# A hybrid diffusion backbone on one core: two projection units placed inside the retention, and another order of the first products after a norm

**Profile.** One profiled execution on the slowest core, in us unless ns is written; L12 is line 12 of the kernel. 1 busy time (PEld: TensorE's weight loads), 2 busy tenths in 40 slices (PEclk: granted clock), 3 DMA queues, 4 the chain that ended last, 5 costly groups with the idle time before them and its releaser, 6 DMA issues.

```text
span 2158.7 us, 26576 instructions
## 1 busy us (share of the span) xinstructions
PE 2137.7 (99%) x10627; PEld 1807.1 (84%) x10627; DVE 1405.5 (65%) x1913; ACT 787.6 (36%) x1143; POOL 0.2 (0%) x4
## 2 busy tenths in 40 slices
PE   9999999999999999999999999999999999999998
PEld 7888888987888888888888888888889888888887
DVE  5677777547588773477777767733335568777765
ACT  4322222444322222242222233222223455556654
POOL 0000000000000000000000000000000000000000
PEclk9999999999999999999999999999999999999999
DMA  9655555431455543345555544433333537765663
GB/s 278 198 165 174 159 167 162 125 100 33 134 160 162 176 148 99 95 131 172 165 171 159 168 128 147 136 98 95 90 98 108 138 87 204 206 183 159 195 187 136
DMA packets 450911, 318.17 MB, mean 147 GB/s; under 512 B 10446, under 2 KB 425062, under 8 KB 450406
## 3 DMA queue, kind: packets, MB, share of 16 engines
q1 hardware_dynamic: 428988, 243.43, 38.8%
q10 hardware_dynamic: 21800, 73.03, 10.6%
HBM read 312.23 MB, written 1.05 MB: 145 GB/s over the span
## 4 chain that ended last, share of the span: by engine, by line
PE 92%; DVE 4%; ACT 2%; issue 1%; DMA 0%; DVEq 0%; ACTq 0%
PE bank L586 22%; PE bank L588 22%; PE bank L587 22%; PE bank L584 9%; PE bank L585 4%; PE bank L866 2%; PE bank L899 1%; DVE LO L1423 1%; PE bank L653 1%; PE bank L654 1%; PE bank L655 1%; ACT HI L995 1%; PE bank L622 1%; PE bank L771 1%; ACT G L1281 1%
## 5 line engine op out<-in xcount | busy, mean ns | idle before, releaser
L1423 DVE TENSOR_TENSOR LO<-RAW,HI 128x1024 fp32r<-128x1024 f32 (+1 forms) x432 | 521.7, 1208 | 415.4 <-ACT HI L995 415.2
L995 ACT ACTIVATE HI<-RAW 128x1024 fp32r<-128x1024 f32 (+1 forms) x432 | 449.4, 1042 | 508.4 <-PE bank L588 468.9
L586 PE MATMUL bank<-Y,HI 128*128 128x512 f32 (+1 forms) x1504 | 573.8, 382 | 0.0
L588 PE MATMUL bank<-Y,LO 128*128 128x512 f32 (+1 forms) x1504 | 571.7, 380 | 0.0
L587 PE MATMUL bank<-Y,HI 128*128 128x512 f32 (+1 forms) x1504 | 571.6, 380 | 0.0
L586 PEld LDWEIGHTS bank<-Y,HI 128*128 128x128 f32 x1504 | 282.9, 188 | 53.9 <-issue 0.7
L587 PEld LDWEIGHTS bank<-Y,HI 128*128 128x128 f32 x1504 | 282.9, 188 | 53.5 <-issue 0.2
L588 PEld LDWEIGHTS bank<-Y,LO 128*128 128x128 f32 x1504 | 282.8, 188 | 53.5
L1434 DVE SCALAR_TENSOR_TENSOR MODACC<-MODRAW,SC,MODACC 128x1024 f32<-128x1024 f32 x224 | 277.2, 1279 | 0.4
L584 PE MATMUL bank<-Y,HI 128*128 128x512 f32 x704 | 247.9, 397 | 0.0
L586 PE MATMUL bank<-Z,HI 128*128 128x512 f32 (+1 forms) x594 | 217.9, 367 | 0.0
(11 more groups left out here) (253 smaller groups left out, 2286.1 us busy)
## 6 DMA issues: line engine op xcount, KB each, us to landing
RAW<-in_ffn_w_up_dram SPq DMA_DIRECT2D x176, 512.0 KB, 4.0
MODRAW<-in_w_mod_dram ACTq DMA_DIRECT2D x128, 512.0 KB, 3.8
RAW<-in_w_in_dram SPq DMA_DIRECT2D x128, 512.0 KB, 4.1
RAW<-in_ffn_w_down_dram SPq DMA_DIRECT2D x70, 512.0 KB, 4.1
RAW<-in_ffn_w_down_dram SPq DMA_DIRECT2D x24, 384.0 KB, 3.9
WM<-in_w_mod_dram SPq DMA_DIRECT2D x16, 512.0 KB, 8.3
RAW<-in_w_ret_out_dram SPq DMA_DIRECT2D x16, 512.0 KB, 4.6
RAW<-in_w_conv_out_dram SPq DMA_DIRECT2D x16, 512.0 KB, 4.3
```

The source lines that it names most:

```text
L586: mm(bank, hi, X[:, k, 0, cols], start=first, stop=False)
L588: return mm(bank, lo, X[:, k, 0, cols], start=False, stop=end)
L995: A(weights(v, 0), raw_weights(v), ACT.Copy).then_inc(hi_done, 1)
L1423: V_.tensor_tensor(weights(v, 1), raw_weights(v), weights(v, 0).bitcast(F32), ALU.subtract).then_inc(lo_done, 1)
```

**Timings so far.**

| what | value |
|---|---|
| time, median of 3 | 2161.32 us (2160.72 to 2162.72) |
| profiled execution | 2160.44 us, span 2158.7 us |
| PE busy | 2137.7 us (99%) |
| DVE busy | 1405.5 us (65%) |
| ACT busy | 787.6 us (36%) |
| granted TensorE clock | 0.999 of full speed |
| PE busy, end of down and first units, 391 to 408 | 16.27 of 17.00 us |
| the same in 1281 to 1298 and in 1646 to 1663 | 16.28 and 16.26 of 17.00 us |
| PE busy, end of out and first units, 916 to 932 | 13.00 of 16.00 us |
| PE busy, ret of layer 0, 490 to 496 and 496 to 527 | 5.50 of 6.00 and 29.31 of 31.00 us |
| PE busy, ret of layer 1, 1729 to 1737 and 1737 to 1762 | 7.08 of 8.00 and 23.24 of 25.00 us |

**Computes.**

```python
for l in range(DEPTH):
    x   = x   + 0.5 * gate * swiglu(modulated_norm(x), w_up, w_down)      # same for ctx
    y   = modulated_norm(x)
    k, v, q, g, cb, cc, cx, gr, gc = split(y @ w_in[l])
    o   = head_rmsnorm(bidir_retention(rope(q), rope(k), v, log_decay))   # 4 heads
    ret = (silu(g) * o) @ w_ret_out
    cnv = (cb * short_conv(cc * cx, conv_w)) @ w_conv_out
    x   = x + gate * ((sigmoid(gr) * ret + sigmoid(gc) * cnv) @ w_out)
    x   = x + 0.5 * gate * swiglu(modulated_norm(x), w_up, w_down)
return rmsnorm(x)
```

**Change tried.** In ret, one g unit (both layers) is placed between the sums of squares of heads 2 and 3, and in layer 1 another between the scores of head 1 and the outputs of head 0; the g stage then starts with the units that are left. In layer 0 the third score tile of head 1 goes to bank 3 instead of bank 0. In the wide layer, g and conv use eight banks instead of four, and DVE and ACT drain g unit 0 and split the units u+3 and u+4 inside ret. At a norm, the third unit takes its turn with the first two in the second half, and after out from the third block on in the first half too; after down, the second half's sum of squares is asked for in the middle of the third unit. The third unit's split is moved within or behind the norm's first half.

```diff
@@ -219,15 +219,20 @@
+            small = s.T == NX
+            after.early, after.acc = 2 if small else 1, []
             def scores(h):
                 for t in range(s.nP):
-                    s.sc[h, t] = p.acc(4 + 2 * (h % 2) + t if t < 2 else 0)
+                    s.sc[h, t] = p.acc(4 + 2 * (h % 2) + t if t < 2 else 3 * (h == 1))
...
             scores(1)
+            if small:
+                after.acc.append(p.acc(0))
             outputs(0)
@@ -237,12 +242,16 @@
             s.hs[2] = p.acc(3)
+            after.acc.append(p.acc(2 if small else 0))
             s.hs[3] = p.acc(3)
-        elif s.kind in ("g", "conv", "gates"):
+        elif s.kind == "g":
+            for c in range(s.early, s.n):
+                s.acc.append(p.acc((0, 2, 1, 3, 4, 5, 6, 7)[c] if s.wide else c % 4))
+        elif s.kind in ("conv", "gates"):
             s.acc = []
                 totals(s.u + c, 1)
-                s.acc.append(p.acc(c % 4))
+                s.acc.append(p.acc(c % (8 if s.wide and s.kind == "conv" else 4)))
         elif s.rows:
@@ -608,42 +617,55 @@
-            def first_pair(s, h, cols, end, between=None):
-                for cc in range(2):
-                    if h == 0:
+            def first_products(s, h, cols, k, units):
+                y = KT * s.halves[h]
+                pe.wait_ge(yhi_done, y + k + 1)
+                for cc in units:
+                    for w in (HI, LO):
+                        mm(B[cc][:, cols], w[(s.u + cc) % SLOTS][:, k * P:(k + 1) * P], Y[:, k, 0, cols],
+                           start=(k == 0 and w is HI), stop=False)
+                pe.wait_ge(ylo_done, y + k + 1)
+                for cc in units:
+                    ins = mm(B[cc][:, cols], HI[(s.u + cc) % SLOTS][:, k * P:(k + 1) * P], Y[:, k, 1, cols],
+                             start=False, stop=(k == KT - 1))
+                    if h == 1 and k == KT - 1:
+                        ins.then_inc(unit_done, 1)
+            def first_four(s, after_out, between):
...
+                def late(cc, h, cols, ks):
+                    if h == 0 and 0 in ks:
                         bank_wait(pe, s.acc[cc])
-                pe.wait_ge(lo_done, s.u + 2)
-                y = KT * s.halves[h]
-                for k in range(KT):
-                    pe.wait_ge(yhi_done, y + k + 1)
-                    for cc in range(2):
-                        for w in (HI, LO):
-                            mm(B[cc][:, cols], w[(s.u + cc) % SLOTS][:, k * P:(k + 1) * P], Y[:, k, 0, cols],
-                               start=(k == 0 and w is HI), stop=False)
-                    pe.wait_ge(ylo_done, y + k + 1)
-                    for cc in range(2):
-                        ins = mm(B[cc][:, cols], HI[(s.u + cc) % SLOTS][:, k * P:(k + 1) * P], Y[:, k, 1, cols],
-                                 start=False, stop=(k == KT - 1))
-                        if end and k == KT - 1:
-                            ins.then_inc(unit_done, 1)
-                if between:
-                    between()
-            def first_four(s, between=None):
+                        pe.wait_ge(lo_done, s.u + cc + 1)
+                    for k in ks:
+                        ins = block_mm(B[cc][:, cols], s.u + cc, k, Y, k, cols, k == 0, k == KT - 1)
+                    if h == 1:
+                        ins.then_inc(unit_done, 1)
                 for cc in range(4):
                     mod_total(s.u + cc)
-                for h, cols in enumerate(HCOLS):
-                    first_pair(s, h, cols, h == 1, between if h == 0 else None)
-                    for cc in (2, 3):
-                        if h == 0:
-                            bank_wait(pe, s.acc[cc])
-                        pe.wait_ge(lo_done, s.u + cc + 1)
-                        for k in range(KT):
-                            ins = block_mm(B[cc][:, cols], s.u + cc, k, Y, k, cols, k == 0, k == KT - 1)
-                        if h == 1:
-                            ins.then_inc(unit_done, 1)
+                for cc in range(2):
+                    bank_wait(pe, s.acc[cc])
+                pe.wait_ge(lo_done, s.u + 2)
+                left, right = HCOLS
+                if after_out:
+                    for k in range(2):
+                        first_products(s, 0, left, k, (0, 1))
+                    late(2, 0, left, range(2))
+                    for k in range(2, KT):
+                        first_products(s, 0, left, k, (0, 1, 2))
+                    between()
+                else:
+                    for k in range(KT):
+                        first_products(s, 0, left, k, (0, 1))
+                    late(2, 0, left, range(4))
+                    between()
+                    late(2, 0, left, range(4, KT))
+                late(3, 0, left, range(KT))
+                for k in range(KT):
+                    first_products(s, 1, right, k, (0, 1, 2))
+                late(3, 1, right, range(KT))
@@ -846,7 +868,7 @@
                             sumsq(s.ss_acc[1], before.sq[KT - 1, 1], last_add(before, 1), HCOLS[1])
-                        first_four(s, between)
+                        first_four(s, before.kind == "out", between)
                     for cc in range(4, s.n):
@@ -915,8 +937,11 @@
+                    g = follows(s)
                     scores(0)
                     scores(1)
+                    if small:
+                        unit(g, 0, g.acc[0], Y)
                     outputs(0)
@@ -926,9 +951,10 @@
                     head_sumsq(2)
+                    unit(g, g.early - 1, g.acc[g.early - 1], Y)
                     head_sumsq(3)
                 elif s.kind in ("g", "conv"):
-                    for cc in range(s.n):
+                    for cc in range(s.early if s.kind == "g" else 0, s.n):
                         unit(s, cc, s.acc[cc], Y)
@@ -1240,10 +1266,10 @@
                     root(nx, 0)
-                    split_upto(nx.u + 1)
-                    y_hi(nx, 0, range(0, 3))
+                    split_upto(nx.u + s.split)
+                    y_hi(nx, 0, range(0, 5))
                     split_upto(nx.u + 2)
-                    y_hi(nx, 0, range(3, KT))
+                    y_hi(nx, 0, range(5, KT))
                     for n in range(tail, KT):
@@ -1306,11 +1332,18 @@
                           ).then_inc(drained[b], 1)
+                    g = follows(s)
+                    if g.wide:
+                        upper_half(g, 0, TMP[:, g.o % 2, HALF:2 * HALF])
                     head_out(0)
                     head_root(0)
+                    if g.wide:
+                        split_upto(g.u + 3)
                     head_out(2)
                     head_root(1)
+                    if g.wide:
+                        split_upto(g.u + 4)
                     head_out(3)
@@ -1321,8 +1354,8 @@
                                 act.wait_ge(gate_done, s.gt + cc - 1)
-                            upper_half(s, cc, TMP[:, o % 2, HALF:2 * HALF])
                             if cc:
+                                upper_half(s, cc, TMP[:, o % 2, HALF:2 * HALF])
                                 operand_hi(s, o - 1, R, product=s.pr + cc)
@@ -1801,7 +1834,9 @@
                         reciprocal(nx, h)
-                        norm(nx, h, {1: nx.u + 1, 4: nx.u + 2} if h == 0 else {})
+                        norm(nx, h, {} if h else {s.split: nx.u + s.split})
+                        if h == 0:
+                            split_upto(nx.u + 2)
                 elif s.kind == "k" or s.kind == "q":
@@ -1877,15 +1912,22 @@
                         V_.tensor_tensor(t, t, TMP[:, 2 * (h % 2) + 1, cols], ALU.add).then_inc(osum_done, 1)
+                    g = follows(s)
                     probs(0)
                     probs(1)
+                    if g.wide:
+                        merge(g, 0, TMP[:, g.o % 2, HALF:2 * HALF])
                     probs(2)
...
                     head_norm(0)
+                    if g.wide:
+                        split_upto(g.u + 3)
                     head_sum(2)
                     head_norm(1)
+                    if g.wide:
+                        split_upto(g.u + 4)
                     head_sum(3)
@@ -1897,7 +1939,7 @@
                         u, o = s.u + cc, s.o + cc
-                        if s.wide:
+                        if s.wide and cc:
                             merge(s, cc, TMP[:, o % 2, HALF:2 * HALF])
```

**Estimate beforehand.** TensorE was taken to bound the kernel nearly everywhere (busy 2137.7 of 2158.7 us). Gains 4.5 + 0.5 + 1.7 + 1.8 - 0.7 = 7.8 us, taken as 7.3 us, gave 2154.0 us, between 2150.5 and 2157.8 us.

**After the run.** The edit hardly moved the run time (-0.46%).

The changed kernel takes 2151.18 us (median of 5, 2151.04 to 2153.75) against 2161.32 us of the kernel before: a ratio of 0.9954, 95% interval 0.9939 to 0.9968, so 10.1 us (0.46%) faster; the interval allows 6.9 to 13.2 us.

What follows compares the result with a forecast made beforehand.

Steps and rivals of the forecast that it cites:

- Waits in the retention: Ret, both layers: g units and a new bank cover waits for DVE, PX and PC, 4.5 us.
- the pipeline's part: Ret: the pipeline's fill at each closed gap saves some 0.5 us more.
- The norm after out: After out: most of 3.0 us idle closes, about 1.1 us returns through the third unit's LO; 1.7 us gained.
- The norms after down: After each down: half a unit covers the sum-of-squares and block waits; 0.6 us each, 1.8 us in three.
- The charge for layer 1's g stage: Layer 1's g: two units fewer ahead, u+5 ready about when PE wants it; 0.7 us taken off.
- Other small new waits: No place named: the summed gain of 7.8 us was lowered to 7.3 us for them.
- The feared case: Layer 1: splits inside ret delay slots 3 us, norm halves 1 us late; 2163 us; chance of slower 0.03.

Runs made afterwards that it cites:

- the retention part alone: Kernel before plus only the change's parts in ret, g and conv, with the old norms: 2155.83 us, ratio 0.9969 to the kernel before.
- the norm part alone: Kernel before plus only the change's parts at the norms, no g unit in ret, old banks: 2157.97 us, ratio 0.9978 to the kernel before.

**Why the prediction was right, and which of its terms were off.**

**The main cause.** The kernel is faster because TensorE, which nearly always limits it, stood idle at six places where it waited for DVE or ACT, and the change puts products that were ready in front of these waits and moves one weight split out of the way of a norm's output. It takes no work away. In the traces the two retention stages gain 2.6 and 2.8 us and the four norms 0.75, 1.5, 0.7 and 0.9 us, 9.3 us in all; 10.1 us were timed (2161.32 to 2151.18 us, ratio 0.9954, interval 0.9939 to 0.9968, which is 6.9 to 13.2 us). At these places TensorE's rows show 10.1 us of idle time before (the same figure as the timed gain by chance) and 2.9 us now. With the retention part alone the kernel gained 5.4 us in its trace (timed ratio 0.9969), with the norm part alone 3.9 us (0.9978), and each left the other's places unchanged to 0.01 us. The forecast was 2154.0 us, and the range from 2150.5 us on held the time with 0.7 us to spare; it was 2.8 us too slow. The terms below, each taken net of the new waits at its place, explain 2.0 us of that (0.4 + 0.6 - 0.2 + 0.7 + 0.5); the rest lies within the scatter of the program's start, 3 us between profiled runs.

**Waits in the retention: right, the pipeline's part too small.** The step said that a whole g unit before head 3's sum of squares, one more before layer 1's outputs, and another bank for the third score tile cover waits of 4.5 us, with 0.5 us more for the pipeline, 5.0 us. All these waits are gone, TensorE's idle time there fell by 4.5 us (2.19 to 0 and 2.67 to 0.35 us), and the two stages gained 5.4 us: 0.9 us instead of 0.5 us did not show as idle time. What is left there is the wait of 0.3 us for a drained output bank, which nothing in the change covers.

**The norm after out: right in kind, close in size partly by luck.** The step said: 3.0 us idle before, about 1.1 us comes back because the third unit's LO (the rounded-off rest of its weights, made by DVE) is wanted after two blocks, 1.7 us gained. 1.5 us were gained. The new wait is there, but only 0.72 us long. On the other side 0.65 us of the 3.0 us is the wait for the norm's first block, which nothing in the change can cover and which stayed, and 0.21 us came new in front of the second half. The errors nearly cancel. Three units on a block cost TensorE 1.08 us, as the step said, and DVE made a block in 0.8 us and not in 1.0 us.

**The norms after down: the mechanism incomplete, the size too small.** The step counted 0.6 us each, 1.8 us in three; measured 0.75, 0.73 and 0.93 us, 2.4 us. It let half a unit in front of the sum of squares cover both that wait (0.39 us) and the wait for a block (0.35 us). It does cover the first, and it is the condition for all of the gain: with the sum of squares asked for first again, each of the three norms lost 0.1 us instead. But the block's wait comes earlier, and what closes it is the move of the third unit's split, which the step left out. With both halves of the split at their old place and PE's new order kept, the block's wait of 0.35 us was back and 0.5 us per norm was left. The move frees the norm's blocks of 1.1 us of DVE's work, and PE can use that only if it has something to do other than to ask for the sum of squares. The step also left out a new wait of 0.29 us for the third unit's LO at each of these norms. By the idle rows 0.74 us fell to 0.29 us, a gain of 0.45 us; another 0.3 us did not show as idle time, and why the last of the three norms gained 0.2 us more than the others stays open.

**The charge for layer 1's g stage: wrong, 0.7 us that never came.** The step saw that the sixth g unit (u+5) would be ready about when PE wants it, and took off 0.7 us. DVE's timeline in the changed kernel:

```profile
1763.85 1.22 DVE L1456 TENSOR_TENSOR LO<-RAW,HI 128x1024 fp32r<-128x1024 f32 x1
```

PE starts unit u+2 at 1756.90 us, a unit takes it 2.77 us, so it wants u+5 at 1765.2 us, and LO is done at 1765.0 to 1765.1 us. The meeting was as close as forecast, and there was no idle time at all. The forecast priced a near miss as if it were half a hit. What keeps it a miss is that units u+3 and u+4 are split inside the retention, where DVE has free time between the head sums: with these two splits left in the g stage TensorE stood still for 2.3 us, and the layer lost 1.3 us instead of gaining 2.8 us; 1.6 us of that difference came from TensorE's clock, which was down to half when it resumed.

**"Other small new waits", 0.5 us: they came, but inside the places already counted.** They are the 0.29 us at each of the three norms after down and the 0.21 us after out, 1.1 us in all, and the gains above are net of them. Elsewhere there are none: between the named places the changed kernel's lead moves by no more than 0.01 us, and from 1855 us to the end by 0.1 us, less than that stretch's scatter. Set against these net gains, the forecast's 0.5 us charges for them a second time.

**The feared case** was 3 us of delayed splits and norm halves 1 us late. On DVE the second half does start later behind the first in all four norms, by a quarter of a microsecond (its reciprocal 14.67 instead of 14.43 us behind the first one after the first down, 14.24 instead of 13.99 us after out). TensorE waits for it after out only, 0.21 us, and layer 1's operands keep up.

**The eight banks** do nothing: with four banks for g and conv the gain of every stage that the change touches stays within 0.04 us. The forecast had given them no term.

**What to carry to other kernels.**

When the limiting engine shows 99% busy, its last gaps are still worth a list: each is a wait for a short chain on other engines, and a piece of later work whose inputs are ready, put in front of the wait, closed it fully here wherever the piece was longer than the wait and its own inputs were ready; where they were not quite (the third unit's LO), a shorter wait took its place. Check then where the moved piece had been used as reserve: here the splits behind it had to move forward too, and without that the gain turned into a loss. Place and order go together: freeing the producer earlier brought nothing as long as the consumer still asked for the wrong thing first.

**What the hardware showed beyond that.**

A stand of TensorE of 2.3 us cost more than its length: in two kernels (2.34 us in layer 1's g stage with the two early splits left there, 2.31 us in the norm after out with DVE's part of the third unit's split put back) the granted clock then fell to 0.50 to 0.55, that is 1.2 GHz instead of 2.4 GHz, and was back within 5 us, a further loss of 1.6 us in each. The longest single waits of the kernel before after its start, 1.7 and 1.4 us in the retention, had no such fall behind them. Two cases don't show that a stand of 2.3 us always does it. The Trainium skill ("TensorE: Matmul & The Clock Gate", What's actually happening) says that the clock's level follows how busy the array has been of late; these rows agree. A forecast of a new wait on TensorE should thus ask whether it is long enough for that.

To compare two traces, the start of the n-th matmul in both was worth more than any timed ratio: stage gains repeated within 0.05 us from kernel to kernel, while the profiled runs' starts differed by 3 us.
